# FFN weights loaded as quarter units on two semaphores of a slot, with at most two transfers under way

## What was changed

For the units of the FFN, the sync engine issues transfers of a quarter unit (1024 columns, 0.5 MB; the last unit has two of them). Quarters of even number count on the slot's first semaphore, those of odd number on a second one, and TensorE waits for both before it uses the unit. Before each quarter but the first two, the sync engine waits until the quarter two before it has landed. The units of the projections are loaded as before.

```diff
--- before.py
+++ after.py
@@ -102,6 +102,8 @@
     FFN_ORDER += [("up", _g) for _g in (2 * _n + 2, 2 * _n + 3) if _g < UPG] + [("down", _n)]
 UNITS = U_FFN0 + len(FFN_ORDER)
 WARM = 3
+PART = D
+AHEAD = 2
 WUQ, WUKV, WGLU = 2 * D, 3 * D, 3 * D + 512
 
 
@@ -385,6 +387,7 @@
         s_const, s_vec, s_win, s_gain, s_store = (sem(n) for n in (
             "constants_loaded", "vectors_loaded", "window_loaded", "gain_loaded", "stored"))
         slot_loaded = [sem(f"weights_loaded{s}") for s in range(RING + 6)]
+        slot_odd = [sem(f"odd_parts_loaded{s}") for s in range(RING + 6)]
         first_loaded = [sem(f"first_tile_loaded{m}") for m in range(3)]
         tile_done = sem("tile_in_psum")
         side_done, side_used = ({n: sem(f"{n}_{what}") for n in ("qss", "tok")} for what in ("in_psum", "used"))
@@ -477,10 +480,15 @@
 
         slot_of = [u % RING if u < U_FFN0 else FFN_SLOTS[(u - U_FFN0) % len(FFN_SLOTS)] for u in range(UNITS)]
         turn = [slot_of[:u + 1].count(slot_of[u]) for u in range(UNITS)]
+        transfers = [(1, 0) if u < U_FFN0 else (2, 2) if u < UNITS - 1 else (1, 1) for u in range(UNITS)]
 
         def loaded(u):
 
-            return slot_loaded[slot_of[u]], 16 * len(slots[slot_of[u]]) * turn[u]
+            return slot_loaded[slot_of[u]], 16 * sum(transfers[v][0] for v in range(u + 1) if slot_of[v] == slot_of[u])
+
+        def odd_loaded(u):
+
+            return slot_odd[slot_of[u]], 16 * sum(transfers[v][1] for v in range(u + 1) if slot_of[v] == slot_of[u])
 
         def slot(u):
             return slots[slot_of[u]][0]
@@ -610,6 +618,7 @@
                 sp.dma_start(slot(0)[:, D * m:D * m + D], a["weights"][0][:, D * m:D * m + D]).then_inc(first_loaded[m], 16)
             sp.dma_start(const[:], a["constants"]).then_inc(s_const, 16)
             sp.dma_start(slot(0)[:, 3 * D:], a["weights"][0][:, 3 * D:]).then_inc(loaded(0)[0], 16)
+            sent = []
             for u in range(1, UNITS):
 
                 for s, n in slot_free(u):
@@ -618,13 +627,17 @@
 
                     sp.wait_ge(krot, 1)
                     sp.dma_start(x2T.rearrange("p k t -> p (k t)"), a["window"]).then_inc(s_win, 16)
-                pieces = slots[slot_of[u]]
-                n = UNIT // len(pieces)
-                for i, piece in enumerate(pieces):
-
-                    m = n if u < UNITS - 1 else min(n, D * (JF - DPU * (DOWNS - 1)) - n * i)
-                    if m > 0:
-                        sp.dma_start(piece[:, 0:m], a["weights"][u][:, n * i:n * i + m]).then_inc(loaded(u)[0], 16)
+                if u < U_FFN0:
+                    sp.dma_start(slot(u), a["weights"][u]).then_inc(loaded(u)[0], 16)
+                    continue
+                parts = sum(transfers[u])
+                for n in range(parts):
+
+                    landed, whole = odd_loaded(u) if n % 2 else loaded(u)
+                    if len(sent) >= AHEAD:
+                        sp.wait_ge(*sent[-AHEAD])
+                    sp.dma_start(weights_at(u, PART * n, PART), a["weights"][u][:, PART * n:PART * n + PART]).then_inc(landed, 16)
+                    sent.append((landed, whole - 16 * ((parts - 1 - n) // 2)))
                 if u == U_FFN0 + len(FFN_SLOTS):
 
                     sp.wait_ge(kv_ready, 1)
@@ -999,6 +1012,7 @@
 
             def up_group(g, u):
                 pe.wait_ge(*loaded(u))
+                pe.wait_ge(*odd_loaded(u))
                 if g == 1:
 
                     pe.wait_ge(x2_sq, 1)
```

## What the kernel has to compute

```
x = x + concatenate([o_a, o_b, o_c, o_d]) @ w_out
h = rmsnorm(x, norm2_g)
gate, val = split(causal_dwconv(h @ ffn_w_up, ffn_conv_w), 2)   # w_up: 1024 x 5632
x = x + (silu(gate) * val) @ ffn_w_down                         # w_down: 2816 x 1024
return rmsnorm(x, final_norm_g)
```

## Baseline

| | us |
|---|---|
| median of 3 runs (lowest, highest) | 341.06 (337.29, 345.22) |
| the profiled execution's own time | 339.2 |
| span of its slowest core (core 6) | 337.4 |
| spans of the other cores | 328.8 to 336.6 |

### One profiled run, no edit

The page is one execution under the profiler, slowest core; times in us unless marked ns, Lnnn a source line. Parts: engine busy times, 40 slices in busy tenths (PEclk is TensorE's granted clock), DMA queues, the critical chain, the costliest instruction groups (busy, mean ns, idle before and its releaser), DMA issues.

```text
span 337.4 us, 8972 instructions; the slowest of 8 cores (328.8 to 337.4 us)
## 1 busy us (share of the span) xinstructions
PE 293.2 (87%) x3988; PEld 212.9 (63%) x3988; DVE 140.3 (42%) x354; ACT 111.7 (33%) x243; POOL 56.5 (17%) x120
## 2 busy tenths in 40 slices
PE   5899999989989999999999299999895577969693
PEld 2344644667778865768996274776885557747470
DVE  1788659613542126532316914434223322334231
ACT  2524943843420301223436328324131201121113
POOL 9310293197010000000705320000000000000000
PEclk9599999999979999999999969599997979999799
DMA  6999352250000015001607007950699999999931
GB/s 118 324 347 317 131 193 57 68 183 2 0 2 2 2 68 183 2 2 33 219 2 253 0 0 229 323 231 3 223 313 327 334 319 328 355 355 340 355 163 31
DMA packets 6405, 56.85 MB, mean 168 GB/s; under 512 B 864, under 2 KB 864, under 8 KB 2912
## 3 DMA queue, kind: packets, MB, share of 16 engines
q1 hardware_dynamic: 6368, 56.30, 51.0%
HBM read 56.03 MB, written 0.26 MB: 167 GB/s over the span
## 4 chain that ended last, share of the span: by engine, by line
PE 75%; DVE 8%; issue 7%; ACT 5%; DMA 2%; POOL 1%; SPq 0%; DVEq 0%; ACTq 0%; POOLq 0%
PE ps L643 71%; PE ps L748 3%; DMA hT<-frame 2%; DVE q L1457 1%; DVE arena L1508 1%; DVE arena L1605 1%; DVE arena L1602 1%; ACT L1056 1%; DVE magz L1661 0%; PE ps L714 0%; DVE gkv L1340 0%; DVE arena L1595 0%; DVE arena L1503 0%; POOL arena L1780 0%; POOL arena L1786 0%
## 5 line engine op out<-in xcount | busy, mean ns | idle before, releaser
L643 PE MATMUL ps<-hT,ring 128*64 128x66 f32 (+2 forms) x432 | 74.2, 350 | 3.1 <-DMA ring<-weights 2.2
L643 PEld LDWEIGHTS ps<-hT,ring 128*64 128x64 f32 (+1 forms) x432 | 35.6, 154 | 32.8 <-issue 25.6
L643 PEld LDWEIGHTS ps<-arena 128*64 128x64 f32 (+1 forms) x828 | 35.2, 146 | 18.2 <-issue 11.0
L643 PE MATMUL ps<-arena 128*64 128x64 f32 (+1 forms) x828 | 40.3, 235 | 6.6 <-DVE gkv L1547 6.6
L643 PE MATMUL ps<-ring,hT 128*128 128x256 f32 x128 | 30.4, 386 | 0.0
L1310 ACT ACTIVATE magz<-const,vec 128x64 f32<-128x64 f32 x44 | 11.7, 336 | 49.2 <-DVE const L1655 49.2
L1528 DVE TENSOR_TENSOR arena<-ps,const 128x512 f32<-128x512 f32 x12 | 8.3, 692 | 44.5 <-PE ps L643 44.5
L643 PEld LDWEIGHTS ps<-ring,hT 128*128 128x128 f32 x128 | 23.6, 190 | 5.0 <-issue 1.7
L643 PE MATMUL ps<-mok,arena 128*64 128x66 f32 x640 | 21.5, 226 | 5.7 <-issue 5.6
L1063 ACT ACTIVATE arena<-ps 64x512 f32<-64x512 f32 x24 | 14.1, 589 | 34.6 <-PE ps L748 34.3
L643 PEld LDWEIGHTS ps<-mok,arena 128*64 128x64 f32 x640 | 21.0, 141 | 6.8 <-issue 6.5
(11 more groups left out here) (292 smaller groups left out, 440.6 us busy)
## 6 DMA issues: line engine op xcount, KB each, us to landing
ring<-weights SPq DMA_DIRECT2D x11, 2048.0 KB, 21.0
arena<-weights SPq DMA_DIRECT2D x8, 2048.0 KB, 28.3
hT<-weights SPq DMA_DIRECT2D x2, 2048.0 KB, 32.1
hT<-frame SPq DMA_DIRECT2D x8, 256.0 KB, 8.2
ring<-weights SPq DMA_DIRECT2D x4, 512.0 KB, 9.8
rot<-weights SPq DMA_DIRECT2D x2, 1024.0 KB, 22.9
s5w<-weights SPq DMA_DIRECT2D x2, 1024.0 KB, 26.0
const<-constants SPq DMA_DIRECT2D x1, 1610.0 KB, 15.0
```

What stands on the lines that cost most here:

```text
L643: return pe.matmul(out, lhsT, rhs, start=start, stop=stop)
```

## Timing with the edit

Slower: a run takes 14.0% more time than it did.

The changed kernel took 387.5 us (median of 4 runs, 386.69 to 388.54) against 341.14 us before: a ratio of 1.140, 95% interval 1.130 to 1.151, so 46 us slower. The profiled execution took 388.22 us; its slowest core is core 0. Some executions of any of these kernels fall into a slower state, in which the cores of one die take longer at a lower clock: the medians and ranges given here are of all runs, the ratios and their intervals of the others alone.

What follows compares the result with a forecast made beforehand. The prediction took the FFN weight stream as the bound: 54 quarters at 1.85 us make 100 us, ending near 339; 7.7 us behind it give 346.7, plus 1.8 between span and time, 348 us. Range 335 to 360.

Steps and rivals of the forecast that it cites:

- What bounds the kernel: FFN part: the weight stream, about 239 to 323.7 us, sets the end; TensorE waits 3.7 us inside it.
- The direction and the form of the loss: FFN weight stream: with two quarters under way each new one waits for a landing; slower by over 2% given 0.50.
- The size of a quarter's step: FFN weight stream: 3.5 us a quarter alone, one landing each 1.85 us with two under way; 54 take 100 us.
- What arrival in order gives back: End of the FFN: units landing in order leave 7.7 us behind the last landing, where 13.7 followed before.
- The strongest way to the other side: FFN stream: two quarters keep all sixteen DMA engines busy at 1.57 us each, in-order gain 6 us: 335 us.
- break-even: FFN stream: the step at which the change neither gains nor loses, put at about 1.68 us a quarter.

## Looking back

### Why the prediction was wrong

**The main cause.** With two transfers of 0.5 MB under way, the sixteen DMA engines of a core have too little queued to bridge the time between the last byte of a transfer and the first of the next. Their busy share in the weight stream fell from 1.00 to 0.72 and the rate from 330 to 207 GB/s (means of the eight cores, 245 to 315 us), the last weights landed at 371 us in place of 322, and the stream sets the end. Shown by runs: with the wait alone taken out, quarters kept, the kernel took 345.2 us in place of 387.5; with the wait kept and transfers of 2 MB in place of 0.5 MB it took 342.4 us; before it was 341.1.

**What bounds the kernel: right for the changed kernel, not for the one before.** The prediction said that the weight stream from about 239 to 324 us sets the end, and took 3.7 us of idle TensorE for a wait inside it. In the changed kernel the stream's last 54 quarters ran from 232.7 to 377.4 us, and the chain that ended last is made of transfers. In the kernel before, the DMA engines were as busy as the prediction said, but TensorE ran a few us behind the stream and did not wait for it. The 3.7 us fall in the middle of the 128 products of one up unit, and TensorE starts a unit only when it is whole (start us, us, what; idle time before):

```profile
309.26 2.04 PE L643 MATMUL ps<-mok,arena 128*64 128x66 f32 x64
315.01 2.76 PE L643 MATMUL ps<-mok,arena 128*64 128x66 f32 x62 [3.71 <-issue]
```

That unit had landed at 305.7 us. The other five waits of 1.9 to 4.1 us between 245 and 325 us on that core were for units that had landed too. Each of the six ended 1.3 to 1.5 us after the core had fetched a 16 KB block of instructions; that TensorE waited for its code fits this, but no run tests it. So the kernel before had slack of a few us against its weights: with quarters and no cap the last weights landed 9 us later than before (mean of eight cores), and the time grew by 3.5 to 4 us.

**The direction and the form of the loss: right.** It said that each new quarter waits for a landing, so that the latency is paid again and again, and forecast a slower kernel. It is what the trace shows, transfer after transfer in the chain.

**The size of a quarter's step: the failed term.** The prediction put the latency of a quarter alone at 1.9 us fixed and 1.57 us of bytes, 3.5 us, and let two under way overlap fully, so that one would land each 1.85 us. On the slowest core the last 54 quarters took 144.8 us, 2.68 us each. Both halves of the prediction's step were too low:

- A quarter alone needed 4.15 us (with one under way the kernel took 492.4 us). By the share of 0.44 at one each 4.15 us, an engine worked on it for 1.83 us on average, and for 2.3 us it did nothing: the engines ran dry one after another, and for about a microsecond of each transfer no packet started at all. My 1.9 us came from transfers of 4 and 128 KB, which landed in 1.7 and 2.3 us at moments when little else moved (the 128 KB are stores of the result besides, not loads), and my 1.57 us from the stream of 16 KB rows. Half of 4.15 is 2.08, 0.23 us above 1.85: over 54 quarters 12 us.
- Two under way did not overlap fully: each then needed 5.2 us, 1.05 us more than alone. That is 0.53 us a quarter, over 54 of them 29 us. By the share, the engines still worked 0.72 x 2.6 = 1.87 us on each quarter, so the work did not grow; only the waiting did. What makes this 1.05 us, bytes of the one in front of those of the other on an engine, or the last of the sixteen engines ending later than the rest, the runs do not tell apart.

Together 41 us; the wait and the issue between two transfers make up the rest of the 2.68 us, 4 us in all. Against that the stream began 6 us earlier than the 239 us of the prediction. It ended at 377.4 us in place of 339, which is 38 of the 40 us between the forecast of 348 and the measured 387.5.

Larger transfers alone were already in the trace of before, and would have warned me. The median of 21 us for 2 MB mixes them with those that landed behind others; between 40 and 195 us five units of the projections were loaded with no other weights under way (KB each, median us to landing):

```profile
ring<-weights SPq DMA_DIRECT2D x5, 2048.0 KB, 10.2
```

At 335 GB/s their bytes are 6.3 us, so 3.9 us come on top, not 1.9.

The Trainium skill, "DMA: Bandwidth & Descriptors", section "Anatomy of one DMA", fits a transfer as a fixed 2.0 us plus its bytes at 436 GB/s, for transfers issued by GpSimd; as an estimate that is 3.2 us for a quarter. Here, issued by the sync engine with all eight cores loading, it was 4.15 us alone, and the measurement decides. The same page, under "Latency and other measured facts", says that the fixed cost grows with the load on the memory; these runs do not separate that part.

**Smaller rows and more transfers: a term that was missing.** I gave them no price. Quarters without the cap kept the engines at a share of 1.00 and moved 311 GB/s in place of 330 (means of eight cores), and the kernel took 1.8% longer than before, interval 0.7 to 2.8.

**What arrival in order gives back: a wrong premise.** The prediction said that in the kernel before, units land close together, and that order would leave 7.7 us behind the last landing in place of 13.7, a gain of 6 us. But the units of the kernel before already landed in order: the last three at 318.2, 323.7 and 326.1 us. What followed the last landing was 337.4 - 326.1 = 11.3 us, because TensorE was behind by then; in the changed kernel it was 386.4 - 377.4 = 9.0 us. So 2.3 us were gained, and by the slower stream, which left TensorE nothing to catch up with; the 1.3 us between 9.0 and the predicted 7.7 are TensorE's clock. This is its end in the changed kernel (start us, us, what; idle time before):

```profile
372.89 6.00 PE L656 MATMUL ps<-hT,gkv 128*64 128x512 f32 x16 [4.17 <-issue]
378.71 1.90 PE L656 MATMUL ps<-ring,gkv 128*64 128x512 f32 x8
```

and the same in the kernel before, where TensorE had no idle time ahead of the first of the two:

```profile
325.76 3.60 PE L643 MATMUL ps<-hT,gkv 128*64 128x512 f32 x15
329.68 1.94 PE L643 MATMUL ps<-ring,gkv 128*64 128x512 f32 x8 [0.32 <-DVE gkv L1666]
```

TensorE had waited 4.17 us for the unit, the granted clock was 0.50 (1.2 GHz) from 371.0 to 377.5 us, and the same product took 6.0 us in place of 3.6. It ended 1.3 us behind the last landing; in 3.6 us it would have ended ahead of it. Even without the loss of rate, arrival in order was worth nothing that could be measured: with whole units and the cap of two, which land in order, the kernel took 342.4 us against 341.7 for the runs of before beside it. There the last two units are under way together and land at 326.2 and 328.7 us, as close to each other as before, and TensorE does the products of both from 326.3 us on (5.5 us), not one of 1.95 us.

**The strongest way to the other side** (latency and bytes overlap, 1.57 us a quarter, 335 us) needed the engines to be full with 1 MB under way, and there the share was 0.72. At 2.1 MB it was 0.95 to 0.97 and the rate about 292 GB/s, at 4.2 MB 0.99 and 320 (means of eight cores). Its numbers were off by their own terms too: 239 + 84.8 + 7.7 + 1.8 is 333.3 us, not 335, and against the median of 341.06 us break-even lies at 1.71 us a quarter, not 1.68, which goes with the profiled execution's 339.2 us. Neither touches the outcome, as the step was 2.68 us.

### What to carry to other kernels

Where a kernel is bound by its transfers, a cap on what is under way is a cap on the rate: bytes under way over the latency at that depth. Take this latency from transfers of the same size under the same load, not from small ones on an idle memory, and don't halve it for two under way: here 0.5 MB took 4.15 us with one under way, 5.2 with two, 7.2 with four, which is 126, 202 and 296 GB/s. If units have to come in order, cap them as large transfers (two of 2 MB cost nothing here), and look first whether they don't land in order already, and whether the order is worth anything behind the last landing. Before you call a gap of TensorE a wait for data, look whether the data had landed. As a rule of thumb the Trainium skill, "DMA: Bandwidth & Descriptors", section "Measured (HBM→SBUF, 128 partitions, SWDGE, issued from GpSimd)", advises transfers of 1 MiB and more; the runs here agree, with 207 GB/s for two of 0.5 MB under way, 293 for two of 1 MB and 320 for two of 2 MB (means of eight cores).

### What the runs showed of the hardware that I had not expected

- The engines' work on 0.5 MB hardly depends on the depth: share times interval is 0.44 x 4.15 = 1.83 us with one under way and 0.72 x 2.6 = 1.87 us with two. What depends on the depth is the time in which an engine has nothing to do, on average 2.3 and 0.7 us a quarter.
- At a full share, transfers of 0.5 MB with 4 KB rows moved 311 GB/s and transfers of 2 MB with 16 KB rows 330 GB/s (means of eight cores).
- A starved TensorE can pay twice. On the slowest core of the changed kernel the product that lay on the path behind a wait of 4.17 us ran at a granted clock of 0.50 and took 6.0 us in place of 3.6. The mean granted clock from 245 to 325 us fell from 0.86 (eight cores of the kernel before, 0.80 to 0.94) to 0.83 with two quarters under way, which is within that spread, and to 0.70 with one.
